# Value projections of a hybrid encoder layer: the four token groups take each of three products in turn

**Profile.** One profiled execution on the slowest core, in us unless ns is written; L12 is line 12 of the kernel. 1 busy time (PEld: TensorE's weight loads), 2 busy tenths in 40 slices (PEclk: granted clock), 3 DMA queues, 4 the chain that ended last, 5 costly groups with the idle time before them and its releaser, 6 DMA issues.

```text
span 1050.1 us, 11019 instructions; the slowest of 8 cores (1045.3 to 1050.1 us)
## 1 busy us (share of the span) xinstructions
PE 946.6 (90%) x4106; PEld 633.5 (60%) x4106; DVE 716.9 (68%) x781; ACT 560.1 (53%) x655; POOL 283.5 (27%) x217
## 2 busy tenths in 40 slices
PE   3999999999999999999999888888888888887875
PEld 2676777778888888887665455455554545443332
DVE  7856556665643322322898777788777888999997
ACT  5444455553221222222777666666665667777775
POOL 7200000000000000000001333333333334999894
PEclk9899999999999999999999999989999998999998
DMA  9674555664222223667899999988989999999940
GB/s 261 180 265 160 180 191 182 190 194 146 81 81 81 81 72 109 209 191 219 271 335 334 342 298 303 311 285 292 305 295 305 289 306 327 340 340 332 334 142 21
DMA packets 35375, 241.02 MB, mean 230 GB/s; under 512 B 4470, under 2 KB 4854, under 8 KB 7158
## 3 DMA queue, kind: packets, MB, share of 16 engines
q1 hardware_dynamic: 33872, 237.52, 69.0%
q10 hardware_dynamic: 1450, 2.80, 1.0%
HBM read 239.77 MB, written 0.52 MB: 229 GB/s over the span
## 4 chain that ended last, share of the span: by engine, by line
PE 50%; DVE 27%; POOL 11%; ACT 7%; issue 4%; DMA 1%; ACTq 1%; POOLq 0%; DVEq 0%
DVE w_lo L808 20%; PE bank L1178 6%; PE bank L1180 6%; PE bank L1179 6%; ACT w_hi L530 5%; PE bank L1159 5%; PE bank L1161 5%; PE bank L1160 5%; PE bank L1192 5%; PE bank L1194 4%; PE bank L1193 4%; POOL tap L484 3%; POOL tap L483 3%; POOL tap L487 3%; DVE tap L1018 2%
## 5 line engine op out<-in xcount | busy, mean ns | idle before, releaser
L808 DVE TENSOR_TENSOR w_lo<-ring,w_hi 128x1024 fp32r<-128x1024 f32 (+1 forms) x412 | 518.9, 1296 | 226.6 <-ACT w_hi L530 224.2
L530 ACT ACTIVATE w_hi<-ring 128x1024 fp32r<-128x1024 f32 x412 | 424.0, 1053 | 294.5 <-PE bank L1180 119.3
L483 POOL TENSOR_TENSOR tap<-tap,tap 128x256 f32<-128x256 f32 x22 | 31.8, 1445 | 712.2 <-DVE tap L1018 712.2
L1192 PE MATMUL bank<-w_hi,n_hi 128*66 128x512 f32 x352 | 146.1, 415 | 36.2 <-DVE w_lo L808 36.1
L1194 PE MATMUL bank<-w_lo,n_hi 128*66 128x512 f32 x352 | 144.0, 409 | 0.0
L1193 PE MATMUL bank<-w_hi,n_lo 128*66 128x512 f32 x352 | 143.8, 409 | 0.0
L519 POOL TENSOR_TENSOR w_lo<-ring,w_hi 128x256 fp32r<-128x256 f32 x94 | 128.9, 1401 | 26.2 <-ACT w_hi L530 26.0
L1159 PE MATMUL bank<-a_hi,w_hi 128*128 128x512 f32 x256 | 106.0, 414 | 19.6 <-DVE w_lo L808 14.9
L1178 PE MATMUL bank<-w_hi,a_hi 128*128 128x512 f32 x256 | 102.5, 400 | 0.0
L1161 PE MATMUL bank<-a_hi,w_lo 128*128 128x512 f32 x256 | 102.5, 400 | 0.0
L1160 PE MATMUL bank<-a_lo,w_hi 128*128 128x512 f32 x256 | 102.4, 400 | 0.0
(11 more groups left out here) (199 smaller groups left out, 1155.8 us busy)
## 6 DMA issues: line engine op xcount, KB each, us to landing
ring<-in_weights SPq DMA_DIRECT2D x203, 1024.0 KB, 7.7
middle<-in_weights SPq DMA_DIRECT2D x13, 1024.0 KB, 8.6
xs<-in_x SPq DMA_DIRECT2D x8, 512.0 KB, 12.4
ring<-in_weights SPq DMA_DIRECT2D x6, 512.0 KB, 14.2
early<-in_weights SPq DMA_DIRECT2D x3, 1024.0 KB, 11.5
bias<-in_bias ACTq DMA_DIRECT2D x1, 1056.0 KB
h<-in_x_own ACTq DMA_DIRECT2D x1, 528.0 KB
gain_row<-in_gain_rows ACTq DMA_DIRECT2D x1, 512.0 KB, 3.5
```

The lines of the kernel that those rows point to most:

```text
L530: nc.scalar.activation(w_hi[n % NSPLIT][:], raw(n), ACT.Copy).then_inc(hi_ready, 1)
L808: nc.vector.tensor_tensor(w_lo[n % NSPLIT][:, cols], raw(n)[:, cols], w_hi[n % NSPLIT][:, cols].bitcast(F32), ALU.subtract).then_inc(lo_re ...
L1192: nc.tensor.matmul(out, x_hi[:, kt, t0:t1], hi, start=kt == 0, stop=False)
```

**Starting point.**

| what | value |
|---|---|
| time, median of 3 runs (lowest, highest) | 1051.39 us (1050.82, 1051.98) |
| span of the profiled execution, slowest core (core 4) | 1050.1 us |
| spans of the 8 cores | 1045.3 to 1050.1 us |
| TensorE matmul busy in the span | 946.6 us (90%) |
| TensorE weight loads busy | 633.5 us (60%) |
| VectorE busy | 716.9 us (68%) |
| ScalarE busy | 560.1 us (53%) |
| value stage | about 292 to 496 us |
| 340 to 390 us: TensorE busy, granted clock | 50.00 us, 1.00 |
| 390 to 440 us: TensorE busy, granted clock | 50.00 us, 1.00 |

**Task.**

```python
a = rmsnorm(h, norm_mix[i])
proj = a @ w_in[i]
hq, hf, hi, hg, aq, ak, av = jnp.split(proj, split_idx, axis=-1)   # 1024 columns each
y_hg = hgrn2_mixer(hq, hf, hi, hg, lb_all[i], hg_norm[i])          # hi: values
y_att = chunk_attention(aq, ak, av, rel_bias[i])                    # av: values
h = h + jnp.concatenate([y_hg, y_att], axis=-1) @ w_out[i]
...
```

**Patch.** Within one contraction tile, all four groups now take the first product, then all four the second, then all four the third. Before, a group took its three products in a row. The products, their order within a bank, the waits and the signals are the same in number; a group's signal still sits on its last matmul.

```diff
@@ window_values(n, c, k)
                     hi, lo = parts(n, kk, S)
+                    x_hi = [a_hi[:, kt, j * P:(j + 1) * P] for j in range(ST)]
+                    x_lo = [a_lo[:, kt, j * P:(j + 1) * P] for j in range(ST)]
                     for j in range(ST):
                         if kt == 0 and c == 0:
...
                         if kt == 0 and c:
                             pe.wait_ge(iv_act if j % 2 == 0 else iv_dve, 2 * (c - 1) + j // 2 + 1)
-                        x_hi, x_lo = a_hi[:, kt, j * P:(j + 1) * P], a_lo[:, kt, j * P:(j + 1) * P]
-                        nc.tensor.matmul(bank[j][:], x_hi, hi, start=kt == 0, stop=False)
-                        nc.tensor.matmul(bank[j][:], x_lo, hi, start=False, stop=False)
-                        mm = nc.tensor.matmul(bank[j][:], x_hi, lo, start=False, stop=kt == KT - 1)
+                        nc.tensor.matmul(bank[j][:], x_hi[j], hi, start=kt == 0, stop=False)
+                    for j in range(ST):
+                        nc.tensor.matmul(bank[j][:], x_lo[j], hi, start=False, stop=False)
+                    for j in range(ST):
+                        mm = nc.tensor.matmul(bank[j][:], x_hi[j], lo, start=False, stop=kt == KT - 1)
                         if kt == KT - 1 and j < ST - 1:
                             mm.then_inc(iv_done, 1)
```

**Outcome.** Change in run time: +0.18%.

The changed kernel takes 1053.27 us (median of 20 runs) against 1051.39 us (median of 20 runs taken with them). Without the five slow runs among these 40 (1095 to 1119 us, a state that both kernels meet) the medians are 1053.03 and 1051.39 us, 1.6 us apart. The ratio is 1.0018, 95% interval 1.0010 to 1.0025: a little slower, by 1.9 us if taken from the ratio; the ends of the interval stand for 1.1 and 2.6 us.

A forecast was written before the change was run, and what follows sets the result against it. TensorE was taken as the limit of the value stage, busy 50.00 us of each 50.00 us. Two boundary waits, 2 x 0.65 = 1.3 us, carried to the end, gave 1052.7 us, range 1051.0 to 1054.2; within 0.2% had 0.76, slower 0.18.

The forecast's parts named there:

- No gain inside a chunk: Value matmuls on TensorE: start 0.23 us apart whether the bank changes or stays, so changing it every time gains nothing.
- The strongest way to the other side: Value matmuls: separate banks save about 0.02 us each, 512 x 0.02 = 10 us, giving 1042 us; faster given 0.06.
- The wait at two boundaries, 2 x 0.65 us: Between value chunks: bank 3 wanted at 399.43, copied until 400.00; about 0.6 us wait, 0.65 with hand-over, twice.
- the hand-over, 0.05 to 0.08 us in the prediction: At a chunk boundary, from a bank's copy ending to the waiting matmul: raises the wait from about 0.6 to 0.65 us.
- Nothing at the first boundary: Between the first two value chunks: small matmuls of another task lie there and hide the wait; no loss.
- Nothing behind the last chunk: After the value stage: copies' readers come 3 us later, occupy TensorE 3.68 us, hiding later copies and weight splits; no loss.
- Carried to the end: From value stage to kernel end: the 1.3 us passes through, since loads and splits behind follow TensorE.

**Why the prediction was right, and what it missed.**

The cause of the slowdown is the hand-over of the four PSUM banks between chunks. With the products in turn, the four banks of a chunk are finished in its last four matmuls, so their copies by ScalarE and VectorE start late and close together, while what comes next on TensorE wants the banks at once. TensorE loses 0.69 and 0.68 us at two boundaries between chunks and 0.35 us ahead of the output projection, 1.72 us in all; the value stage grows from 203.83 to 205.44 us (mean of 8 cores; the ordinary steps between matmuls give a little back), the kernel from 1051.39 to 1053.27 us. The forecast was 1052.7 us, with a time within 0.2% of before as the likeliest outcome; the ratio of 1.0018 lies near the edge of that, and its interval reaches past it. That this is the cause, and not the order inside the chunks, was shown both ways: with only the first and last contraction tile of each chunk put back to the old order the stage took 203.83 us again (time ratio to before 1.0001), and with only these two tiles changed it took 205.32 us (ratio 1.0017).

- *No gain inside a chunk.* The prediction read from the trace of before that a matmul follows another after 0.23 us whether the bank changes or not, and concluded that changing it every time saves nothing. Right: with 672 of the 768 value matmuls changing bank each time and the boundaries as before, the stage kept its length to 0.01 us. The strongest way to the other side, 0.02 us saved a matmul or 10 us in all, does not exist in this kernel; no run showed those 0.02 us. The Trainium skill, Perfetto Trace Analysis, section Matmuls under Optimizing Tensor Performance, asks that independent matmul groups rotate through PSUM banks so that the copies of one group overlap the next group's matmuls. The trace agrees with its reason: before, the copies of banks 0 to 2 started while later banks' matmuls ran, and no matmul waited. It is when a group ends that counts; changing the bank inside open groups brought nothing, and letting all of them end together took most of this overlap away.
- *The wait at two boundaries, 2 x 0.65 us.* Right in size: 0.69 and 0.68 us. The path was the forecast one only in part. The prediction let ScalarE's two copies and VectorE's two run one behind the other and compared the end of bank 3's copy with the time at which the next chunk would come to it. It counted no wait of the next chunk's first matmul, though by its own numbers bank 0's copy would end at 398.96 and that matmul was due at 398.74. In the trace bank 0's copy holds this first matmul up by 0.39 us, and bank 3's copy then the fourth. With the first tile alone in the old order, where only bank 0's copy is in the way, a boundary lost 0.46 to 0.48 us; so bank 3 adds about 0.2 us. The sum still comes out near 0.65 us, because bank 3 is the last to come free, whichever bank was waited for first. That the small terms nearly cancel is luck: the second copy of a pair starts a little before the first is over in the records (1.27 us for two of ScalarE, 1.41 for two of VectorE, against 1.38 and 1.50 in the sum); the hand-over, 0.05 to 0.08 us in the prediction and read from no row, took 0.14 us from the end of bank 0's copy to the first matmul and 0.05 us from the end of bank 3's copy to the fourth; and the step behind a matmul that was held up took 0.31 to 0.34 us instead of 0.23, which the prediction left out.
- *Nothing at the first boundary.* Right: 54.42 us before and 54.51 us after for the first chunk with what lies behind it. 0.8 us of small matmuls of another task stand there, and each copy ends before its bank is wanted.
- *Nothing behind the last chunk.* This is the step that failed: "Behind the last chunk the copies' readers come 3 us later and occupy TensorE for 3.68 us, which hides the later copies". That holds for the readers of the copied values, but bank 0 itself has a second claimant: the output projection writes its first chunk into it and comes straight behind the value stage. It waited 0.35 us for the copy of bank 0. With the last tile in the old order this wait was gone; with only the first tile in the old order it was there. The term was 0 in the sum and should have been 0.35 us: 1.37 + 0.35 is 1.72 us, nearer to the measured 1.61 us of the stage than the 1.3 us that was forecast.
- *Carried to the end.* The kernel with only the two end tiles changed lost 1.49 us in the stage and 1.7 us in its time, the whole change 1.61 us and 1.6 us by the medians, 1.9 us by the ratio. Both agree with a loss that passes through in full; the intervals of the times, some 0.8 to 1 us to either side, would not show a small part given back or added later.

The halves were told apart as well. With the last tile alone in the old order, so that the banks are finished one by one but wanted all at once, the stage took 204.50 us; with the first tile alone in the old order, finished late but wanted one by one, 205.02 us. Expected ahead were 204.5 us, from steps and copies in the trace of before and a hand-over of 0.06 us, and 205.0 us, from the waits seen in the trace after the change. That they agree to 0.02 us is in part luck: a boundary lost 0.41 to 0.42 us in the one and 0.46 to 0.48 us in the other, where 0.33 and 0.40 us were expected, and ordinary steps a little shorter than before made up for it.

**What to carry to other kernels.**

When several PSUM accumulators are filled side by side and then reused, the order inside the accumulation was free only in the middle here: at the end it decides when each bank can be copied, at the start when each is wanted. Finishing and starting them one by one, in the same order, gives each copy the time of the other banks' matmuls. To price such a change, list for every bank its last matmul, its copy and its next writer, and look for the next writer beyond the loop too: here the stage behind it took the same bank.

**What the runs showed of the hardware.**

Two things were not expected. The length of the value stage repeats to 0.01 us on all eight cores where TensorE waits for nothing in it (203.83 us before, 203.82 to 203.83 with the end tiles in the old order), though the cores reach it up to 2.9 us apart; in the four kernels with waits in it, it spreads over 0.1 to 0.4 us between cores. The losses at the hand-overs differ by less than 0.03 us between the cores of one run; the spread sits in the ordinary steps, and its cause is open. So one profiled execution can settle a difference of a few tenths of a microsecond in such a stage, where the time of the whole kernel needs many runs.

And a value matmul that was held up is followed by the next after 0.31 to 0.35 us instead of 0.23, so each wait at a chunk boundary costs about 0.1 us beyond itself. This is not peculiar to waits: in the kernel before, a value matmul behind small matmuls, with no idle time ahead of it, shows the same 0.31 us.

```profile
297.70 1.00 PE L1306 MATMUL bank<-qg,kg 128*128 128x64 f32 x8
298.51 0.48 PE L1178 MATMUL bank<-w_hi,a_hi 128*128 128x512 f32 x1
298.82 0.39 PE L1179 MATMUL bank<-w_hi,a_lo 128*128 128x512 f32 x1
```

The output projection's first matmul, whose weight loads have 66 columns instead of 128, also waited and is followed after 0.26 us (498.76 to 499.02).
